# Weighted squares of a final norm on VectorE, a third projection block on the first 512 tokens, and the last raw blocks by 512 tokens

**Trace summary.** How to read it: one execution, slowest core, us unless ns; L and a number is a source line. 1 busy time by engine, 2 the same in 40 slices (tenths; PEclk the granted TensorE clock), 3 DMA queues, 4 the chain that set the end, 5 groups by cost and what they waited for, 6 DMA issues and landing times. The chain is left out here.

```text
span 3680.0 us, 37948 instructions
## 1 busy us (share of the span) xinstructions
PE 3421.9 (93%) x16476; PEld 2588.1 (70%) x16476; DVE 1477.4 (40%) x2063; ACT 1063.2 (29%) x1532; POOL 302.3 (8%) x304
## 2 busy tenths in 40 slices
PE   6899999888787999999999979989998999999999
PEld 2445556656564888888887756778886888888887
DVE  5155434555533411111335434265563343433433
ACT  4122222343312311111115554333423332222211
POOL 1000001121200200000003000021111200000000
PEclk9999999989889999999999989999998999999999
DMA  5011110000003111110212200000001211111211
GB/s 223 29 58 58 58 53 15 23 12 12 12 4 144 75 46 46 54 50 29 92 46 80 78 23 25 22 1 1 1 1 74 110 43 49 46 46 35 92 43 72
DMA packets 34965, 182.28 MB, mean 50 GB/s; under 512 B 4229, under 2 KB 4229, under 8 KB 21616
## 3 DMA queue, kind: packets, MB, share of 16 engines
q1 hardware_dynamic: 21600, 128.98, 10.0%
q0 software_dynamic: 13200, 50.88, 3.6%
HBM read 161.89 MB, written 17.96 MB: 49 GB/s over the span
## 5 line engine op out<-in xcount | busy, mean ns | idle before, releaser
L523 PE MATMUL ps<-r,r 128*128 128x512 f32 x2656 | 1056.9, 398 | 18.0 <-DVE r L1927 16.9
L524 PE MATMUL ps<-r,r 128*128 128x512 f32 x2656 | 1048.8, 395 | 0.0
L525 PE MATMUL ps<-r,r 128*128 128x512 f32 x2656 | 1048.4, 395 | 0.0
L513 PE MATMUL ps<-ar 128*128 128x512 f32 (+6 forms) x2740 | 658.3, 395 | 24.5 <-ACT ar L1369 8.1
L523 PEld LDWEIGHTS ps<-r,r 128*128 128x128 f32 x2656 | 501.3, 189 | 145.2 <-issue 24.5
L524 PEld LDWEIGHTS ps<-r,r 128*128 128x128 f32 x2656 | 501.7, 189 | 117.1 <-issue 2.9
L525 PEld LDWEIGHTS ps<-r,r 128*128 128x128 f32 x2656 | 501.6, 189 | 116.7
L513 PEld LDWEIGHTS ps<-ar 128*128 128x128 f32 (+3 forms) x2740 | 372.6, 180 | 278.8 <-issue 237.8
L1369 ACT ACTIVATE ar<-ps 128x512 f32<-128x512 f32 (+3 forms) x336 | 173.8, 540 | 836.8 <-PE ps L513 275.4
L1920 DVE TENSOR_TENSOR r<-ar,r 128x1024 fp32r<-128x1024 f32 (+1 forms) x170 | 206.3, 1213 | 322.4 <-ACT r L1331 322.2
L1331 ACT ACTIVATE r<-ar 128x1024 fp32r<-128x1024 f32 (+1 forms) x170 | 174.6, 1033 | 544.0 <-PE ps L525 511.9
(11 more groups left out here) (269 smaller groups left out, 3075.6 us busy)
## 6 DMA issues: line engine op xcount, KB each, us to landing
ar<-in_w_mod SPq DMA_DIRECT2D x24, 1024.0 KB, 4.9
ar<-in_w_gu SPq DMA_DIRECT2D x22, 1024.0 KB, 4.9
ar<-in_w_up SPq DMA_DIRECT2D x22, 1024.0 KB, 4.8
ar<-in_w_in SPq DMA_DIRECT2D x19, 1024.0 KB, 4.8
ar<-in_w_dn SPq DMA_DIRECT2D x32, 512.0 KB, 3.5
x<-ar POOLq DMA_DIRECT2D x48, 256.0 KB, 2.3
ar<-x POOLq DMA_DIRECT2D x24, 512.0 KB, 7.1
ar<-in_xT POOLq DMA_DIRECT2D x16, 512.0 KB, 11.7
```

What stands on the lines that cost most here:

```text
L513: ins = M.matmul(o, lhs, rhs, start=n == 0, stop=n == len(pairs) - 1)
L523: M.matmul(o, whk, hi[k][:, a:a + n], start=k == 0, stop=False)
L524: M.matmul(o, whk, lo_[k][:, a:a + n], start=False, stop=False)
L525: ins = M.matmul(o, wlk, hi[k][:, a:a + n], start=False, stop=k == nk - 1)
```

**Old kernel.**

| what | value |
|---|---|
| time, median of 3 runs | 3675.61 us (3675.42 to 3676.32) |
| profiled execution, its own time | 3681.84 us |
| profiled execution, span | 3680.0 us |
| TensorE busy over the span | 3421.9 us (93%) |
| VectorE, ScalarE, GpSimd busy | 1477.4 us, 1063.2 us, 302.3 us |
| mean granted TensorE clock | 0.966 of full |
| 1975 to 2050 us (final norm): TensorE busy, granted clock | 66.62 of 75 us, 0.93 |
| 2145 to 2210 us (memory keys and values beside the windows) | 44.50 of 65 us, 0.84 |
| 2370 to 2402 us (end of the raw blocks, first RWKV inputs) | 20.86 of 32 us, 0.83 |

**Task.**

```python
# end of first_block: x = rms_norm(x, final_norm_g), then second_block:
h = rms_norm_2(x, mix_norm_g)
proj = h @ w_in                      # 19 blocks of 128 columns here
qa, ka, va, pb, qm = parts           # window attention, RWKV, memory queries
qa, ka = per-head rms norms; out_a = sliding_window_attention(qa, ka, va, sinks, rel_bias)
pb = token_shift(pb, rwkv_mu)        # a shift by one token, mixed with mu
out_b = rwkv7_mixer(pb, ...)         # chunked scan, heads of 64
mk, mv = split(rms_norm_2(mem, mem_norm_g) @ w_mem_kv)
out_m = memory_attention(rms_norm_2(qm), rms_norm_2(mk), mv)
x = x + concat(out_a, out_b, out_m) @ w_out
```

**Modification.** There are four parts.

1. The final norm. The scaled squares on ScalarE are gone. A new `weighted` on VectorE multiplies each plain square by g^2 and adds it to the second accumulator, in order of k. Its eight steps for the first half stand behind the last residual of that half; those for the second half stand between the residuals, two tiles behind. GpSimd now adds only the plain squares. Two buffers are left for squares, so ScalarE's square k waits for weighted step k-2. TensorE's second sum is one matmul rather than two.
2. The projection. Block 2 is done on the first half of the tokens ahead of block 0 on the second half; its weights are split ahead, into a home of their own.
3. The window stage. The second block of memory keys stands ahead of the sums of head 6, and ScalarE's copy of the first memory values is one step earlier.
4. The last five raw blocks. They yield after each 512 tokens rather than after 1024, and `prepare(0)` takes its turn ahead of them in each round, on all three engines.

```diff
# weights of projection block 2 get a home of their own
-        split(("pj", m), ("pj", m // 2), 1024 * (m % 2))
+        split(("pj", m), ("pj", m // 2), 1024 * (m % 2), home=("last", 1) if m == 2 else None)
...
-    sq_f = [[r5.tile(512), r5.tile(512)] for _ in range(2)]
+    sq_f = [r5.tile(512), r5.tile(512)]
...
# TensorE
         def fin_sums(a):
-            half_sum(("fin", a), acc_f[0], sq_f[0][1])
-            half_sum(("fing", a), acc_f[1], sq_f[1][1], v_step, ("mean", a))
+            half_sum(("fin", a), acc_f[0], sq_f[1])
+            o = claim(("sum", "fing", a), next_of(ALL), (v_step, ("mean", a)))
+            pe.wait_ge(*v_step.at(("fing", a, 7)))
+            M.matmul(o, ONE, acc_f[1], start=True, stop=True).then_inc(*product(("sums", "fing", a)))
...
             block_2(("pj", 1), 0)
+            block_2(("pj", 2), 0)
             block_2(("pj", 0), 512)
             block_2(("pj", 1), 512)
             head_sums(("head", 0), sq_h[0], 1024)
             for i in range(2, 5):
-                for a in (0, 512):
-                    block_2(("pj", i), a)
+                if i > 2:
+                    block_2(("pj", i), 0)
+                block_2(("pj", i), 512)
...
+            mem_keys(1)
             head_sums(("head", 6), sq_6, 1024, BF)
-            mem_keys(1)
...
-                for a in (0, 512):
-                    ins = dot3(ps[:, b * 512 + a:b * 512 + a + 512], name, 8, h2, hlo, a, 512)
-                ins.then_inc(*product(name))
+                dot3(ps[:, b * 512:b * 512 + 512], name, 8, h2, hlo, 0, 512)
+                yield
+                dot3(ps[:, b * 512 + 512:b * 512 + 1024], name, 8, h2, hlo, 512, 512).then_inc(*product(name))
                 yield
...
-            together(raws(range(5, 10), (0, 1, 3)), prepare(0))
+            together(prepare(0), raws(range(5, 10), (0, 1, 3)))
...
# ScalarE
             for k in range(8):
                 act.wait_ge(*v_res.at(("dn", 1, 2, k, a)))
-                half_squares(("fin", a), k, hxt[k][:, a:a + 512], sq_f[0], acc_f[0])
-                half_squares(("fing", a), k, hxt[k][:, a:a + 512], sq_f[1], acc_f[1], v("gfin", k))
+                if k > 1:
+                    act.wait_ge(*v_step.at(("fing", a, k - 2)))
+                if k == 0 and a:
+                    act.wait_ge(*v_step.at(("fing", 0, 7)))
+                half_squares(("fin", a), k, hxt[k][:, a:a + 512], sq_f, acc_f[0])
...
+            copy(("mv", 0), mv[:, 0:256], bank(("mv", 0), 256))
             yield
-            copy(("mv", 0), mv[:, 0:256], bank(("mv", 0), 256))
...
-                if in_two:
-                    yield
+                yield
...
# VectorE
             if tag == 1:
+                for k in range(8):
+                    weighted(k, 0)
                 for m in range(8):
                     dve.wait_ge(*v_res.at(("dn", 1, 1, m, 512)))
                     residual(("dn", 1, 2, m, 512), m, 512, gate(m))
                     if m == 0:
                         fin_half(0)
-                        split(("pj", 0))
-                        split(("pj", 1))
+                        for i in range(3):
+                            split(("pj", i))
+                    elif m > 1:
+                        weighted(m - 2, 512)
+                weighted(6, 512)
+                weighted(7, 512)
                 fin_half(512)
+
+        def weighted(k, a):
+
+            sq = sq_f[k % 2] if k else acc_f[0]
+            dve.wait_ge(*a_sq.at(("fin", a, k)))
+            if k:
+                dve.wait_ge(*v_step.at(("fing", a, k - 1)))
+                V.scalar_tensor_tensor(acc_f[1], sq, g2f[:, k:k + 1], acc_f[1], ALU.mult,
+                                       ALU.add).then_inc(*v_step(("fing", a, k)))
+            else:
+                if a:
+                    dve.wait_ge(*product.at(("sums", "fing", 0)))
+                V.tensor_scalar(acc_f[1], sq, g2f[:, 0:1], None, ALU.mult).then_inc(*v_step(("fing", a, 0)))
...
# GpSimd
                 pool.wait_ge(*v_res.at(("dn", 1, 2, k, a)))
-                add(("fin", a), k, sq_f[0], acc_f[0])
-                add(("fing", a), k, sq_f[1], acc_f[1])
+                if k == 1:
+                    pool.wait_ge(*v_step.at(("fing", a, 0)))
+                add(("fin", a), k, sq_f, acc_f[0])
```

More of the change, by code:

```diff
@@ L307, in emit @@
     gx, gc, g2 = small[:, 16:24], small[:, 24:32], small[:, 32:40]
+    g2f = small[:, 56:64]
     def hsrc(k, a, n):
@@ L1696, in second_inputs @@
             act.wait_ge(*v_lo.at(("h2", (7, 0))))
-            split(("pj", 0))
-            split(("pj", 1))
+            for i in range(3):
+                split(("pj", i))
             fin_half(512)
             for i in range(5):
-                if i:
-                    split(("pj", i + 1) if i < 4 else ("va",))
+                if i in (1, 2):
+                    split(("pj", i + 2))
+                elif i == 4:
+                    split(("va",))
                 copy(("pj", i, 0), HEADS[i][0][:, 0:512], bank(("pj", i, 0)))
@@ L1744, in beside_windows @@
             yield
-            yield from raws(range(5), True)
+            yield from raws(range(5))
         def windows():
@@ L1780, in windows, with raws @@
                 next(beside, 0)
-        def raws(ns, in_two=False):
+        def raws(ns):
             for n_ in ns:
@@ L1884, in finish @@
                 yield
-            together(raws(range(5, 10)), prepare(0))
+            together(prepare(0), raws(range(5, 10)))
             for s in STEPS:
@@ L2350, in down @@
                         fin_half(0)
-                        split(("pj", 0))
-                        split(("pj", 1))
-                fin_half(512)
+                        for i in range(3):
+                            split(("pj", i))
+                    elif m > 1:
+                        weighted(m - 2, 512)
+                weighted(6, 512)
+                weighted(7, 512)
+                fin_half(512)
+        def weighted(k, a):
[9 more added lines that the diff above has]
+                V.tensor_scalar(acc_f[1], sq, g2f[:, 0:1], None, ALU.mult).then_inc(*v_step(("fing", a, 0)))
         def fin_half(a):
@@ L2666, in vector_program @@
                                ALU.mult).then_inc(*v_step())
+        dve.wait_ge(*v_step.last())
+        gf = vec[:, VECS["gfin"][0]:VECS["gfin"][0] + 8]
+        V.tensor_tensor(g2f, gf, gf, ALU.mult).then_inc(*v_step())
         dve.wait_ge(*v_step.last())
```

**Estimate beforehand.** The prediction took TensorE, 93% busy, to bound all four places; 20 us from the windows, 6 from the raw blocks and 2 from the final norm sum to 28 us, so 3648 us, range 3636 to 3662.

**After the run.** Run time stayed within half a per cent, down by 0.32%.

| what | before | after |
|---|---|---|
| time, median of 6 runs | 3675.97 us (3672.05 to 3681.51) | 3662.3 us (3660.93 to 3672.11) |
| ratio to before, 95% interval | | 0.9968 (0.9954 to 0.9981) |
| profiled execution, its own time | 3681.84 us | 3661.14 us |
| profiled execution, span | 3680.0 us | 3659.3 us |
| TensorE busy over the span | 3421.9 us | 3414.6 us |

What follows compares the result with a forecast made beforehand.

Steps and rivals of the forecast that it cites:

- 20 us from the window stage: Window stage: three waits of memory work for banks ScalarE empties late go, about 17 us, plus 3 us from faster clocked matmuls.
- 6 from the last raw blocks: Last raw blocks: waits behind them go, with the clock about 13 us, less 7 us for prepare(0) standing first; net 6.
- 2 from the final norm: Final norm: second-half wait of 3.96 us goes, but TensorE waits about 4 us in the first half; net 2, either sign.
- The 17 us: Window stage: memory pieces find their banks already copied and the softmax chain has slack, saving about 17 us.
- The 3 us: Window stage: a further 3 us from matmuls running at a faster clock.
- The first term: Behind the last raw blocks: waits of 5.61 and 5.53 us go, with the clock about 13 us back.
- The second: Ahead of the raw blocks: prepare(0)'s first matmuls need a late sigmoid and tables, costing 7 us.
- the strongest way to the other side: Norm stalls TensorE 8 us, prepare's tables 10, windows bound by softmax chain: about 3684 us; slower was given 0.02.

**Why the prediction was wrong.**

The measured time is 3662.3 us for a forecast of 3648. It was forecast as 20 us from the window stage, 6 from the last raw blocks and 2 from the final norm. In the traces the window stage gave 9.5, the last raw blocks 4.2 less 1.1 in the stage behind them, and the final norm 0.2.

**What made the kernel faster.** The window part: memory work on TensorE put one step earlier beside the window attention. Put on the kernel before by itself it took 3662.7 us for 3675.6, all that the whole change brings. Three pieces of memory work had waited 17.9 us for banks that ScalarE emptied late; with the second keys ahead of head 6's sums and the first values copied a step earlier those waits are gone.

**The step that failed: "the softmax chain between has slack: about 17 us, and 3 us more from faster clocked matmuls".** The stage gave 9.5 us in the profiled execution.
- The 17 us. TensorE's idle time over six steps fell from 25.3 to 14.8 us, 10.5 and not 17. ScalarE does its work in program order, and between the exponentials of one step and the copies of the next stand square roots by logarithm and exponential, with two and four table loads of 1.28 us. Before, they ran beside the memory matmuls and scores that the old waits had held up (the four loads, from 2196.81 to 2203.40 us, beside 5.39 us of matmuls and 3.18 us of scores). With the memory matmuls done earlier TensorE stood at the copies behind the loads, 3.21 and 2.71 us, and 2.33 us at a bank whose copy also waits for the exponentials. Shown: with the table loads left out the two waits fell to 1.62 and 0.25 us and the idle time to 9.4.
- The 3 us. The busy time over these steps did not fall (67.5 us before, 68.5 after). In the changed kernel the clock goes to its lower level, 1.2 of 2.4 GHz, behind the wait of 2.33 us, and twelve matmuls take 5.91 us for 3.18. With the window part alone the same wait was followed by full clock: 61.7 us busy, and the stage 15.2 us shorter. With that wait taken away by an earlier copy it was 62.0 us busy, the stage 16.5 us shorter and the kernel 3658.3 us. So the term lay between a loss of 1 us and a gain of 6, by whether the clock falls behind one small wait. What decides that stays open.

**The last raw blocks: 13 us back behind them, 7 paid ahead.** The first term was right: from the last raw block's copy to the first RWKV group it was 17.0 us and is 3.7. The second was 9.2 us. Of these 5.4 are a wait ended by a table that is transferred only when the window stage ends, and about 3.4 the low clock behind it (6.8 us at half speed). That leaves 4.15 us and not 6. The rest was not foreseen at all: the RWKV stage behind takes 436.3 to 436.9 us in four kernels without this part, and with it 438.0 in two and 447.1 and 447.2 in two others. In the last two TensorE is busy for some 23 us at clock 0.50 from the start of the first group; behind the same waits of 0.82 and 0.77 us the clock stayed full in the first two. Without this part most of the low clock fell into waits. Timed, this part brings nothing that the runs can show: without it the rest of the change took 3660.6 us, with it 3662.3, and alone it took 3682.8 us for 3675.6, an interval from no change to 10 us slower. Eight of its ten runs alone were 7 to 20 us slower than the other two, at a lower granted clock (0.962 to 0.966 for 0.967). The slow stretch would fit that, as it made the RWKV stage 9 us longer where a trace has it, but the trace of this kernel is of one of the two, so that is not shown, and how often the stretch comes stays open.

**The final norm: net 2, "with either sign possible".** This part takes the scaled squares from ScalarE and GpSimd and gives VectorE weighted sums in their place. The forecast had the waits in the right places and one of them too short; the net was 0.2 us, and alone this part took 3675.7 us for 3675.6. In the first half the wait of TensorE was 7.58 us and not 4. I had priced six adds of GpSimd at 1.25 us each behind the last residual, 7.5 us. Beside VectorE's weighted steps an add takes 1.50 us and one starts every 1.67, so the six took 10.1 us, and a weighted step takes 1.44 us, where VectorE's operation of the same form and size takes 0.74 us (at 1995.79, where GpSimd does nothing). The Trainium skill, "SBUF — State Buffer", Who interferes with whom, says that a VectorE instruction with two inputs in SBUF contends with a GpSimd instruction that reads SBUF; this trace agrees, with 1.44 us for 0.74. In the second half the wait fell from 3.96 to 1.61 us rather than to nothing, as the adds start every 1.71 us there. Block 2 of the projection, done on the first half of the tokens first, covered the wait for h2 as forecast: the longest such wait was 3.5 us and is 0.3.

The direction was right; the strongest way to the other side, a window stage bound by the softmax chain which leaves the waits under other names, is what happened to 7 of its 18 us.

**What to carry to other kernels.**

A wait that is removed is worth its length only if the engine that releases the next piece has slack too: read that engine's queue, with its table loads, in the step behind the wait before counting the whole. Work of another engine that was hidden beside the matmuls which the wait had held up is hidden no longer when these matmuls move ahead, and becomes the next wait. Where the clock may fall behind every short wait, count no gain from it, and judge a change of some 10 us by the stages of several traces and not by one pair of spans.

**What was not expected of the hardware.**

The same wait of 2.33 us, in the same order of matmuls, was followed by full clock in two kernels (the window part alone, and the whole change without the table loads) and by some 13 us at clock 0.50 with TensorE busy almost throughout in two others (the whole change, and all of it but the raw part); that is worth 6 to 7 us of busy time. The same split came at the start of the RWKV stage behind waits of under a microsecond, with some 23 us at clock 0.50 in two kernels of four. The Trainium skill, "TensorE: Matmul & The Clock Gate", What's actually happening, calls the number of slow matmuls at a kernel's start run-variable, 6, 11 or 14 in one and the same kernel. The traces here show a variation of that kind behind a wait in mid-kernel, with either outcome for the same 2.33 us; they do not show its cause.

Runs of one kernel spread more than the effects of its parts. The kernel before went from 3668.0 to 3683.9 us, and a stage of 1170 us that no kernel changed differed by up to 7.1 us between profiled executions.
